# Another order of high parts, gates, hidden parts and products in the expert loop of a hybrid decoder kernel

## The chip, the cores and the metric

The kernel runs on one core of one Trainium2 chip. The metric is the device time of the whole program in microseconds (us). Three executions of the kernel before gave 2964.70, 2964.72 and 2966.57 us, median 2964.72. Engines in the profile: PE is TensorE (PEld its weight loads), DVE is VectorE, ACT is ScalarE, POOL is GpSimd, SP is SyncE, which issues the loads.

## The reference

The reference is a two-layer decoder trunk over 256 tokens of width 1024. Only its last part matters here, the mixture of experts of layer 1:

```python
def moe_swiglu(h, router, w_gate, w_up, w_down):
    logits = (h @ router).astype(jnp.float32)
    top_val, top_idx = lax.top_k(logits, TOP_K)          # 2 of 8
    top_p = jax.nn.softmax(top_val, axis=-1)
    gates = jnp.einsum('btk,btke->bte', top_p, jax.nn.one_hot(top_idx, N_EXPERTS, dtype=jnp.float32))
    out = jnp.zeros(h.shape, jnp.float32)
    for e in range(N_EXPERTS):
        out = out + gates[..., e:e + 1] * swiglu(h, w_gate[e], w_up[e], w_down[e])
```

with `swiglu(h, g, u, d) = (silu(h @ g) * (h @ u)) @ d` and a hidden width of 3584. Everything is float32.

## The kernel before

Everything ahead of the experts (two mixers with three branches each, two cross attentions, the dense feed-forward of layer 0) takes the first 2020 us and is not touched. Each engine runs its own instruction list in a fixed order that is written out by hand; engines wait for one another by counting semaphores.

**The expert loop.** Eight experts (`NE`), each in seven steps (`STEPS`) of 512 hidden columns: 56 steps, numbered n, with e the expert and f the step in it. The tokens of an expert are gathered into columns (a matmul by a selection mask), so a step works on as many columns as the expert has tokens, at least 96. Results are scattered back to the tokens by another matmul.

**Weights.** A step needs six pieces of 128 x 2048 float32 (1.049 MB): two of the gate matrix, two of the up matrix, two of the down matrix. SyncE loads each into one of six slots of `ring` (`load_moe`, line 613), in order, when the slot is free: that is when VectorE has made the low part of the piece six before (`w_lo`). A float32 product is made as three bf16 matmuls (`PASSES`), so each piece is split. ScalarE writes its high part in bf16 (`hi`, line 1989) once the load has landed and TensorE has finished with the high part made six pieces before (`part_free`). VectorE then writes the low part, the piece less its high part (`lo`, line 2680), and TensorE may use it.

**TensorE, per step n** (`moe`): `up(n, 0)`, the gate matrix, two halves of 48 matmuls (line 1368); side work at point 0; `up(n, 2)`, the up matrix, the same; side work at point 1; `down(n-1, 0)`, 48 matmuls (line 1385) of the step before; side work at point 2; `down(n-1, 1)`. Both `up` need both of their two pieces.

**Side work** uses bank 7 alone. `side_round` gives it by f and point: in f=1 and at point 0 of f=2 output columns of the expert before are turned to rows (`turned`, "y"); at point 1 of f=2 the weighted scatter mask is turned ("w"); from point 2 of f=2 to point 2 of f=3 the outputs are scattered ("s", line 1412); from f=4 to point 1 of f=6 the next expert's tokens are gathered ("g", line 1303). TensorE's next side work waits until bank 7 has been emptied: by ScalarE (lines 1995, 2030, 2038) for y, w and g, by VectorE (`scattered`, line 2695) for s. These evacuations stand in ScalarE's and VectorE's lists where `side(n, 0)`, `side(n, 1)` and `side(n, 2)` are.

**The hidden columns.** When half of `up(n, 0)` is done, ScalarE applies silu (`gate`, line 2004), once for each half. VectorE multiplies with the up result in PSUM (`product`, line 2688). ScalarE writes the high part of that (`hidden_hi`, line 2012), GpSimd the low part (line 1518), then `down` may start.

**Once an expert.** In f=1 ScalarE empties the four output banks (`outputs`, line 2021), which the turning of outputs waits for. In f=0 VectorE makes the next gather mask (`picked`, line 2670), in f=5 the scatter mask (`weighted`, line 2703).

Of the kernel before, what the change touches and what calls it, by code (L numbers as in the profile page):

```python
# [145 lines left out]
def build(nc, x, mem, consts, params, w_in, w2, a2, v1, v2, w_uq, w_uk, w_uv, w_qI, w_mix, xa_q, xa_kv, xa_o,  # L146
          ff_g, ff_u, ff_d, router, me_g, me_u, me_d, final_norm, v_first, out):
    ctx = ExitStack()
    with ctx:
# [306 lines left out]
        def used(n, phase):  # L456

            return (6 * n - 2 if n else 0) + 1 + phase

        def part_free(c):  # L460

            c -= FFN_BUFS
            n, i = (0, c) if c < 4 else ((c - 4) // 6 + 1, (c - 4) % 6)
            return used(n, (1, 1, 3, 3, 4, 5)[i])
# [1058 lines left out]
        def _(act):  # L1523
# [452 lines left out]
            def moe():  # L1976
# [3 lines left out]
                def hi():  # L1980

                    b = nff[0] % FFN_BUFS
                    act.wait_ge(S[f"slot{b}"], ffn_due[nff[0]])
                    nff[0] += 1
                    if made[0] >= FFN_BUFS:

                        act.wait_ge(S["mo_used"], part_free(made[0]))
                    made[0] += 1
                    sc.activation(w_parts[b][0], ring[:, b * FFN_SLOT:(b + 1) * FFN_SLOT], ACT.Copy).then_inc(S["w_hi"], 1)  # L1989
# [7 lines left out]
                def gate(q):  # L1997

                    act.wait_ge(S["mo_used"], used(q // 2, q % 2))
                    if q >= 4:  # L2000

                        act.wait_ge(S["mo_al"], q - 3)
                    b = (4 * (q // 2) + q % 2) % 3
                    sc.activation(sil[:, q % 4], bk(b).rearrange("p (a b) -> p a b", a=2), ACT.Silu).then_inc(S["silu"], 1)
# [9 lines left out]
                def outputs(e):  # L2014

                    act.wait_ge(S["mo_used"], used(STEPS * (e + 1), 5 if e < NE - 1 else 1))
                    if e:

                        act.wait_ge(S["mo_yb"], 4 * e)
                    for b in range(4):  # L2020
                        sc.activation(yT[:, 2 * b:2 * b + 2, :], bk(3 + b).rearrange("p (a b) -> p a b", a=2), ACT.Copy).then_inc(S["mo_y"], 1)
# [18 lines left out]
                def side(n, point):  # L2040

                    kind, e, r = side_round(n, point)
                    if kind == "g":
                        gathered(e, r)
                    if kind == "y":
                        turned(e, r)
                    if kind == "w":
                        weights_of_slots(e)
# [12 lines left out]
                for n in range(NE * STEPS):  # L2061
                    e, f = n // STEPS, n % STEPS
                    more = n < NE * STEPS - 1
                    if e and f == 1:
                        outputs(e - 1)
                    if n:
                        hi()
                        hi()
                    gate(2 * n)
                    if more:  # L2070
                        hi()
                    side(n, 0)
                    gate(2 * n + 1)
                    if more:
                        hi()
                    side(n, 1)
                    if more:
                        hi()
                    hidden_hi(2 * n)
                    if more:  # L2080
                        hi()
                    hidden_hi(2 * n + 1)
                    side(n, 2)
                hi()
                hi()
# [35 lines left out]
        def _(dve):  # L2121
# [551 lines left out]
            def moe():  # L2673

                def lo():

                    b = nff[0] % FFN_BUFS
                    nff[0] += 1
                    dve.wait_ge(S["w_hi"], nff[0])
                    v.tensor_tensor(w_parts[b][1], ring[:, b * FFN_SLOT:(b + 1) * FFN_SLOT], w_parts[b][0], ALU.subtract  # L2680
                                    ).then_inc(S["w_lo"], 1)

                def product(q):

                    dve.wait_ge(S["silu"], FF // P + q + 1)
                    dve.wait_ge(S["mo_used"], used(q // 2, 2 + q % 2))
                    b = (4 * (q // 2) + 2 + q % 2) % 3
                    v.tensor_tensor(sil[:, q % 4], bk(b).rearrange("p (a b) -> p a b", a=2), sil[:, q % 4], ALU.mult).then_inc(S["mo_act"], 1)  # L2688

                def scattered(e, r, o=7):  # L2690

                    t, h = r // 2, r % 2
                    dve.wait_ge(S["mo_sc"], 4 * e + r + 1)
                    x_ = xt[:, t, h * 512:(h + 1) * 512]
                    v.tensor_tensor(x_, bk(o), x_, ALU.add).then_inc(S["mo_x"], 1)

                def weighted(e):

                    if e:

                        dve.wait_ge(S["mo_gtr"], e)
                    for t in range(TT):
                        i = v.tensor_scalar(gpick[:, t, :], C("slot"), rm[:, t, e:e + 1], gates[:, t, e:e + 1], ALU.is_equal, ALU.mult)
                    i.then_inc(S["mo_GA"], 1)

                def side(n, point):

                    kind, e, r = side_round(n, point)
                    if kind == "s":
                        scattered(e, r)  # L2710

                v.tensor_copy(ident_b, C("ident")).then_inc(*c.inc("mo_xT"))
                lo()
                lo()
                route()
                places()
                for r in (1, 3, 5, 7):
                    dve.wait_ge(S["mo_g0"], r + 1)
                    k0 = 2 * (r % 4)
                    v.tensor_copy(xg[:, 0, r // 4, k0:k0 + 2, :], bk(r).rearrange("p (a b) -> p a b", a=2)).then_inc(S["mo_gat"], 1)  # L2720
                lo()
                lo()
                for n in range(NE * STEPS):
                    e, f = n // STEPS, n % STEPS
                    more = n < NE * STEPS - 1
                    if f == 0 and e < NE - 1:
                        picked(e + 1)
                    if f == 5:
                        weighted(e)
                    if n:  # L2730
                        lo()
                        lo()
                    side(n, 0)
                    product(2 * n)
                    if more:
                        lo()
                    product(2 * n + 1)
                    side(n, 1)
                    if more:
                        lo()  # L2740
                    side(n, 2)
                    if more:
                        lo()
                        lo()
                lo()
                lo()
                for r in range(4):
                    scattered(NE - 1, r, 4 + r % 3)
                dve.wait_ge(S["mo_x"], 4 * NE)
# [79 lines left out]
```

## Time and profile before

| what | value |
|---|---|
| median of three runs | 2964.72 us |
| the profiled execution, its own time | 2964.72 us |
| its span (first to last instruction) | 2962.5 us |
| busy in the span: PE, DVE, ACT, POOL | 2585.5, 1710.2, 1460.3, 359.0 us |
| expert loop, from the first to the last product | 2026.7 to 2927.7 us |
| mean granted TensorE clock | 0.957 of 2.4 GHz |

The page divides the span into 40 slices of 74 us. In the last twelve, the expert loop, DVE reads 9 (90% or more) and the loads run at 379 to 391 GB/s; the loop is bound by other things than the 2000 us before it, in which TensorE leads. Busy time of an engine says how long its instructions ran, not that it was what the others waited for.

### The profile page before, as it was taken

What the parts mean: (1) busy time and instruction counts of PE and PEld (TensorE: products, weight loads), DVE (VectorE), ACT (ScalarE), POOL (GpSimd) and SP (SyncE); (2) the same over time, 40 slices, a digit from 0 to 9 for tenths busy, and PEclk for the clock granted to TensorE, in tenths of its full rate; (3) what the DMA queues carried; (4) which work ended last, traced back from release to release, by engine and by line L of the source; (5) the groups of instructions that cost most, each with busy time, mean ns of one, the idle gap of its engine ahead of it and who ended that gap; (6) DMA issues with size and microseconds to landing.
All of it is one profiled execution on the core that took longest, in us unless ns stands there. A gap on an engine that the chain in (4) does not pass through costs nothing.

```text
span 2962.5 us, 67151 instructions
## 1 busy us (share of the span) xinstructions
PE 2585.5 (87%) x29799; PEld 2115.7 (71%) x29818; DVE 1710.2 (58%) x1990; ACT 1460.3 (49%) x1904; POOL 359.0 (12%) x180
## 2 busy tenths in 40 slices
PE   6988898899887989888988999787898898998987
PEld 5866666677565768666666777457888888888886
DVE  2445453244214542445463234128999999999996
ACT  2233334323223431333344232137889889889885
POOL 0000001000000000000001000002334232323232
PEclk9999998999999999999999999998999999999999
DMA  5411021123226634311121133237999999999995
GB/s 178 154 35 58 17 90 40 25 90 118 96 71 214 213 122 125 103 41 31 48 68 37 44 107 101 99 135 272 386 379 391 385 388 385 384 388 385 386 388 200
DMA packets 304032, 531.34 MB, mean 179 GB/s; under 512 B 18528, under 2 KB 145760, under 8 KB 303360
## 3 DMA queue, kind: packets, MB, share of 16 engines
q1 hardware_dynamic: 303600, 525.99, 50.4%
q8 instruction: 236, 3.87, 0.5%
q10 hardware_dynamic: 144, 1.05, 0.1%
q14 instruction: 52, 0.43, 0.0%
HBM read 524.91 MB, written 2.10 MB: 178 GB/s over the span
## 4 chain that ended last, share of the span: by engine, by line
PE 53%; DVE 31%; ACT 8%; issue 6%; DMA 1%; ACTq 0%; DVEq 0%; SPq 0%
DVE arena L2680 22%; PE bank L797 11%; PE bank L698 9%; PE bank L768 4%; PE bank L1268 4%; PE bank L1227 4%; PE bank L763 3%; PE bank L716 2%; DVE yacc L2688 2%; PE bank L1284 2%; PE bank L642 2%; PE bank L1016 1%; PE bank L1368 1%; ACT arena L1874 1%; PE bank L873 1%
## 5 line engine op out<-in xcount | busy, mean ns | idle before, releaser
L2680 DVE TENSOR_TENSOR arena<-ring,arena 128x2048 bf16<-128x2048 f32 x336 | 831.8, 2520 | 5.7 <-ACT arena L1989 5.7
L1989 ACT ACTIVATE arena<-ring 128x2048 bf16<-128x2048 f32 x336 | 639.7, 1910 | 95.6 <-PE bank L1368 24.4
L1368 PE MATMUL bank<-arena 128*128 128x0 bf16 x10752 | 491.3, 209 | 99.9 <-DVE arena L2680 92.2
L1368 PEld LDWEIGHTS bank<-arena 128*128 128x128 bf16 x10752 | 478.2, 100 | 114.7 <-DVE arena L2680 100.6
L797 PE MATMUL bank<-feat,ring 128*128 128x256 f32 x1664 | 434.3, 400 | 8.4 <-ACT ring L1554 2.3
L1518 POOL TENSOR_TENSOR arena<-yacc,arena 128x512 bf16<-128x512 f32 x112 | 301.1, 2700 | 1001.7 <-ACT arena L2012 1001.7
L797 PEld LDWEIGHTS bank<-feat,ring 128*128 128x128 f32 x1664 | 308.6, 196 | 87.1 <-issue 42.9
L1385 PEld LDWEIGHTS bank<-arena 128*128 128x128 bf16 x5376 | 238.1, 98 | 20.6 <-issue 18.4
L1385 PE MATMUL bank<-arena 128*128 128x0 bf16 x5376 | 245.3, 206 | 5.5 <-POOL arena L1518 2.7
L698 PE MATMUL bank<-feat,ring 128*128 128x256 f32 x1056 | 232.7, 384 | 5.6 <-issue 5.6
L698 PEld LDWEIGHTS bank<-feat,ring 128*128 128x128 f32 x1056 | 203.1, 193 | 35.3 <-issue 7.1
L1495 POOL TENSOR_TENSOR arena<-arena 64x512 f32<-64x512 f32 x16 | 23.1, 1443 | 1161.3 <-ACT arena L1656 980.2
L642 PE MATMUL bank<-cs,arena 128*128 128x128 f32 (+1 forms) x424 | 73.2, 311 | 80.6 <-DVE arena L2144 51.7
L1561 ACT ACTIVATE arena<-bank 128x256 f32<-128x256 f32 x120 | 46.0, 383 | 186.3 <-PE bank L698 88.5
L2192 DVE TENSOR_TENSOR arena<-bank,cs 128x256 f32<-128x256 f32 x144 | 61.2, 425 | 118.0 <-PE bank L763 71.8
L1268 PE MATMUL bank<-arena 128*128 128x256 bf16 x1056 | 119.0, 275 | 10.2 <-DVE arena L2577 10.2
L642 PEld LDWEIGHTS bank<-cs,arena 128*128 128x128 f32 (+1 forms) x424 | 55.3, 160 | 95.3 <-issue 39.1
L1268 PEld LDWEIGHTS bank<-arena 128*128 128x128 bf16 x1056 | 104.2, 99 | 25.6 <-issue 10.6
L768 PE MATMUL bank<-arena 64*64 64x128 f32 (+1 forms) x1536 | 103.7, 277 | 6.6 <-ACT arena L1575 4.2
L763 PEld LDWEIGHTS bank<-arena 64*64 64x64 f32 x1280 | 47.8, 141 | 81.6 <-issue 43.6
L763 PE MATMUL bank<-arena 64*64 64x64 f32 x1280 | 56.9, 231 | 55.4 <-ACT arena L1575 32.4
L1561 ACT ACTIVATE ring<-bank 128x256 f32<-128x256 f32 x50 | 19.2, 383 | 162.5 <-PE bank L698 162.5
(353 smaller groups left out, 3426.7 us busy)
## 6 DMA issues: line engine op xcount, KB each, us to landing
ring<-in_moe_w_gate SPq DMA_DIRECT2D x112, 1024.0 KB, 8.2
ring<-in_moe_w_up SPq DMA_DIRECT2D x112, 1024.0 KB, 7.8
ring<-in_moe_w_down SPq DMA_DIRECT2D x112, 1024.0 KB, 8.2
ring<-in_w_in SPq DMA_DIRECT2D x76, 1024.0 KB, 5.1
ring<-in_xa_w_kv SPq DMA_DIRECT2D x16, 1024.0 KB, 5.4
ring<-in_ffn_w_gate SPq DMA_DIRECT2D x11, 1024.0 KB, 5.4
ring<-in_ffn_w_up SPq DMA_DIRECT2D x11, 1024.0 KB, 5.5
ring<-in_ffn_w_down SPq DMA_DIRECT2D x11, 1024.0 KB, 6.7
```

Of the source, the lines that this page charges most:

```text
L642: return tr_(o, i_, C("ident")[0:i_.shape[0], 0:i_.shape[0]])
L698: m = mm(o, w[:, k, j * P:(j + 1) * P], src[:, k, :], start=k == 0, stop=k == kt - 1)
L763: m = mm(quarter(bk(2 + i), q)[p_], vu[p_, q, 0:64], w[p_, b % 2, 64 * q:64 * q + 64], start=False, stop=True, skip_group_check=True)
L768: m = mm(bk4(4 + i)[p_, q, f], w[p_, b % 2, 64 * q:64 * q + 64], vu[p_, q, f], start=False, stop=True, skip_group_check=True)
L797: m = mm(o, w[:, k, j * P:(j + 1) * P], src[:, k, :], start=k == 0, stop=k == KT - 1)
L1227: m = mm(bk(4 + 2 * h + t), src[:, 4 * half + k, t * P:(t + 1) * P], w[:, k, :], start=half == 0 and k == 0, stop=half == 1 and k == 3)
L1268: m = mm(bk(b, col, T), w[wi][:, k, j * P:(j + 1) * P], feat_parts[xi][:, k, :], start=n == 0 and k == 0, stop=n == 2 and k == KT - 1)
L1368: m = mm(o, w[k // 4][wi][:, k % 4, col:col + P], xg[:, e % 2, xi, k, :].shape_from_register(width[e % 2]), start=i == 0 and k == 0, stop= ...
L1385: m = mm(o, w[wi][:, j, d * P:(d + 1) * P], act_parts[xi][:, 2 * (pair % 4) + j, :].shape_from_register(width[e % 2]), start=f == 0 and h ...
L1518: nc.gpsimd.tensor_tensor(act_parts[1][:, pair, :], sil[:, q % 4], act_parts[0][:, pair, :], ALU.subtract).then_inc(S["mo_al"], 1)
L1989: sc.activation(w_parts[b][0], ring[:, b * FFN_SLOT:(b + 1) * FFN_SLOT], ACT.Copy).then_inc(S["w_hi"], 1)
L2680: v.tensor_tensor(w_parts[b][1], ring[:, b * FFN_SLOT:(b + 1) * FFN_SLOT], w_parts[b][0], ALU.subtract).then_inc(S["w_lo"], 1)
```

## The change

Two orders are written anew, in `moe` of ScalarE and `moe` of VectorE. No operation, wait or buffer is added or removed. The lists of TensorE, GpSimd and SyncE are the same.

```diff
@@ ScalarE
                     more = n < NE * STEPS - 1
+                    if n:
+                        hi()
                     if e and f == 1:
                         outputs(e - 1)
+                    gate(2 * n)
                     if n:
                         hi()
-                        hi()
-                    gate(2 * n)
+                    gate(2 * n + 1)
+                    side(n, 0)
                     if more:
                         hi()
-                    side(n, 0)
-                    gate(2 * n + 1)
-                    if more:
-                        hi()
-                    side(n, 1)
-                    if more:
                         hi()
                     hidden_hi(2 * n)
                     if more:
                         hi()
                     hidden_hi(2 * n + 1)
+                    side(n, 1)
+                    if more:
+                        hi()
                     side(n, 2)
@@ VectorE
                     more = n < NE * STEPS - 1
+                    if n:
+                        lo()
+                        lo()
                     if f == 0 and e < NE - 1:
                         picked(e + 1)
                     if f == 5:
                         weighted(e)
-                    if n:
-                        lo()
-                        lo()
-                    side(n, 0)
+                    side(n, 0)
+                    if more:
+                        lo()
                     product(2 * n)
                     if more:
                         lo()
@@
                     side(n, 1)
                     if more:
                         lo()
+                        lo()
                     side(n, 2)
-                    if more:
-                        lo()
-                        lo()
```

ScalarE's list in one step with gathers at all three points (f=5 of the first expert), before, from the second hi of the step to its end (L1989 hi, L2004 gate, L1995 evacuation of a gather, L2012 hidden part):

```order
L1989 ACTIVATE arena<-ring 128x2048 [waits mo_used,slot0]
L2004 ACTIVATE yacc<-bank 128x512 [waits mo_al,mo_used]
L1989 ACTIVATE arena<-ring 128x2048 [waits mo_used,slot1]
L1995 ACTIVATE arena<-bank 128x512 [waits mo_g0]
L2004 ACTIVATE yacc<-bank 128x512 [waits mo_al,mo_used]
L1989 ACTIVATE arena<-ring 128x2048 [waits mo_used,slot2]
L1995 ACTIVATE arena<-bank 128x512 [waits mo_g0]
L1989 ACTIVATE arena<-ring 128x2048 [waits mo_used,slot3]
L2012 ACTIVATE arena<-yacc 128x512 [waits mo_used,mo_act]
L1989 ACTIVATE arena<-ring 128x2048 [waits mo_used,slot4]
L2012 ACTIVATE arena<-yacc 128x512 [waits mo_used,mo_act]
L1995 ACTIVATE arena<-bank 128x512 [waits mo_g0]
```

The same step with the change, from its first hi on:

```order
L1989 ACTIVATE arena<-ring 128x2048 [waits mo_used,slot5]
L2004 ACTIVATE yacc<-bank 128x512 [waits mo_al,mo_used]
L1989 ACTIVATE arena<-ring 128x2048 [waits mo_used,slot0]
L2004 ACTIVATE yacc<-bank 128x512 [waits mo_al,mo_used]
L1995 ACTIVATE arena<-bank 128x512 [waits mo_g0]
L1989 ACTIVATE arena<-ring 128x2048 [waits mo_used,slot1]
L1989 ACTIVATE arena<-ring 128x2048 [waits mo_used,slot2]
L2012 ACTIVATE arena<-yacc 128x512 [waits mo_used,mo_act]
L1989 ACTIVATE arena<-ring 128x2048 [waits mo_used,slot3]
L2012 ACTIVATE arena<-yacc 128x512 [waits mo_used,mo_act]
L1995 ACTIVATE arena<-bank 128x512 [waits mo_g0]
L1989 ACTIVATE arena<-ring 128x2048 [waits mo_used,slot4]
```

The evacuation of point 1 moved from ahead of both hidden parts to behind them, the one of point 0 behind the second gate, and the first gate from behind two hi to behind one.

VectorE's list around f=5 of the first expert, before (L2680 lo, L2688 product, L2703 scatter mask; the first row of three lo ends f=4):

```order
L2680 TENSOR_TENSOR arena<-ring,arena 128x2048 [waits w_hi] x3
L2703 TENSOR_SCALAR arena<-cs,arena,gates 128x256 x2
L2680 TENSOR_TENSOR arena<-ring,arena 128x2048 [waits w_hi] x2
L2688 TENSOR_TENSOR yacc<-bank,yacc 128x512 [waits mo_used,silu]
L2680 TENSOR_TENSOR arena<-ring,arena 128x2048 [waits w_hi]
L2688 TENSOR_TENSOR yacc<-bank,yacc 128x512 [waits mo_used,silu]
L2680 TENSOR_TENSOR arena<-ring,arena 128x2048 [waits w_hi] x5
```

and with the change, the same place (of the first four lo two end f=4):

```order
L2680 TENSOR_TENSOR arena<-ring,arena 128x2048 [waits w_hi] x4
L2703 TENSOR_SCALAR arena<-cs,arena,gates 128x256 x2
L2680 TENSOR_TENSOR arena<-ring,arena 128x2048 [waits w_hi]
L2688 TENSOR_TENSOR yacc<-bank,yacc 128x512 [waits mo_used,silu]
L2680 TENSOR_TENSOR arena<-ring,arena 128x2048 [waits w_hi]
L2688 TENSOR_TENSOR yacc<-bank,yacc 128x512 [waits mo_used,silu]
L2680 TENSOR_TENSOR arena<-ring,arena 128x2048 [waits w_hi] x5
```

Both products stand one lo later than before.

## Rows read from the trace of the kernel before

**Rows 1.** The page: span and busy times of the engines.

```profile
span 2962.5 us, 67151 instructions
PE 2585.5 (87%) x29799; PEld 2115.7 (71%) x29818; DVE 1710.2 (58%) x1990; ACT 1460.3 (49%) x1904; POOL 359.0 (12%) x180
```

**Rows 2.** Busy time by stretch; PEclk is the granted clock.

```profile
core 0: us, PE busy (x) PEld busy (x) DVE busy (x) ACT busy (x) POOL busy (x), PEclk, DMA share, GB/s
2136.00:2928.00 792.00, 705.46 (x14364) 658.23 (x14370) 790.07 (x443) 691.03 (x594) 260.85 (x95) 0.99 1.03 384
```

**Rows 3.** The instructions of line 2688: shortest, median, longest, first and last start.

```profile
L2688 DVE TENSOR_TENSOR yacc<-bank,yacc x112: 673/678/692, 2026.7 to 2927.7; 128x512 f32<-128x512 f32 x112
```

**Rows 4.** Timeline, 2429 to 2447 us: start, length, engine, line, count, idle before.

```profile
2429.82 6.68 DVE L2680 TENSOR_TENSOR arena<-ring,arena 128x2048 bf16<-128x2048 f32 x3
2436.43 0.68 DVE L2688 TENSOR_TENSOR yacc<-bank,yacc 128x512 f32<-128x512 f32 x1
2437.03 2.28 DVE L2680 TENSOR_TENSOR arena<-ring,arena 128x2048 bf16<-128x2048 f32 x1
2439.52 0.60 PE L1303 MATMUL bank<-arena 128*128 128x256 bf16 x4
2439.95 2.20 PE L1385 MATMUL bank<-arena 128*128 128x0 bf16 x48
2442.21 4.24 PE L1368 MATMUL bank<-arena 128*128 128x0 bf16 x96
2442.29 0.62 ACT L2012 ACTIVATE arena<-yacc 128x512 bf16<-128x512 f32 x1
2442.81 0.59 ACT L1995 ACTIVATE arena<-bank 128x512 bf16<-128x512 f32 x1
2443.29 3.71 ACT L1989 ACTIVATE arena<-ring 128x2048 bf16<-128x2048 f32 x2
2445.19 3.25 DVE L2680 TENSOR_TENSOR arena<-ring,arena 128x2048 bf16<-128x2048 f32 x1
2446.89 0.59 ACT L2004 ACTIVATE yacc<-bank 128x512 f32<-128x512 f32 x1
```

**Rows 5.** Groups and waits, 2080 to 2800 us: busy, mean ns, idle before; total, times, longest.

```profile
L2680 DVE TENSOR_TENSOR arena<-ring,arena 128x2048 bf16<-128x2048 f32 x264 | 654.5, 2523 | 1.9 <-ACT arena L1989 1.9
L1989 ACT ACTIVATE arena<-ring 128x2048 bf16<-128x2048 f32 x264 | 503.0, 1911 | 72.1 <-DMA ring<-in_moe_w_up 19.4 <-DMA ring<-in_moe_w_down 15.9 <-DMA ring<-in_moe_w_gate 15.1
PE bank L1368 <- DVE arena L2680: 69.2, 48, 2.8
```

**Rows 6.** Loads in the same stretch: bandwidth in 40 slices, and its mean.

```profile
GB/s 392 381 374 391 392 381 355 390 394 394 391 385 388 379 387 385 382 393 392 383 393 376 393 383 392 375 386 380 391 385 395 395 380 383 376 389 390 392 383 394
DMA packets 116781, 277.89 MB, mean 386 GB/s; under 512 B 4209, under 2 KB 4209, under 8 KB 116664
```

**Rows 7.** Timeline at the last products: VectorE, then ScalarE.

```profile
2927.05 1.28 DVE L2688 TENSOR_TENSOR yacc<-bank,yacc 128x512 f32<-128x512 f32 x2
2927.76 1.23 ACT L2012 ACTIVATE arena<-yacc 128x512 bf16<-128x512 f32 x2 [4.18 <-DVE yacc L2688]
```

**Rows 8.** Timeline: a scatter with the group behind it, and output evacuations.

```profile
2422.41 2.20 PE L1385 MATMUL bank<-arena 128*128 128x0 bf16 x48
2424.58 1.98 PE L1412 MATMUL bank<-feat,arena 128*128 128x512 f32 x4
2426.40 2.20 PE L1385 MATMUL bank<-arena 128*128 128x0 bf16 x48
2147.99 2.04 ACT L2021 ACTIVATE arena<-bank 128x512 f32<-128x512 f32 x4
```

**Rows 9.** TensorE behind a wait of 2.75 us, and the stretch it falls in.

```profile
2492.45 5.84 PE L1368 MATMUL bank<-arena 128*128 128x0 bf16 x96 [2.75 <-DVE arena L2680]
2492.48:2495.90 3.42, 3.42 (x44) 3.42 (x45) 3.42 (x2) 3.42 (x5) 0.89 (x1) 0.50 1.04 388
```

## The prediction

> **What bounds the kernel now.** I read the page's busy times first, then the stretch in which the change lies. The profiled execution has a span of 2962.5 us and took 2964.72 us, which is also the median of the runs shown, so times from the trace are added to 2964.7 without scaling [rows 1]. The change touches only the loop over 8 experts with 7 steps each (56 steps), so nothing before about 2020 us can move. Between 2136 and 2928 us VectorE is busy 790 of 792 us, ScalarE 691, TensorE 705, GpSimd 261, at a granted TensorE clock of 0.99, that is 2.4 GHz nearly throughout [rows 2]. The step length comes from the products (line 2688): two a step, 112 in all, the first at 2026.7 and the last at 2927.7 us. That is 901 us over 55 steps and one more product, 16.4 us a step [rows 3].
>
> VectorE has six low-part subtractions (lo, line 2680) a step. They start 2.20 us apart when nothing disturbs them (6.68 us for three, the last one lasting 2.28) [rows 4]. Two of them a step are longer, 3.25 us, when GpSimd's subtraction (line 1518) takes its turn: 0.97 us each [rows 4]. The rest of VectorE's step is two products of 0.68 us, 0.60 apart. So 6 x 2.20 + 2 x 0.60 + 2 x 0.97 = 16.3 us: VectorE alone fills the step. Its waiting for ScalarE's high parts (hi, line 1989) is 1.9 us in 720, while ScalarE waits for loads in three rows of 15 to 19 us [rows 5]. The loads run at 386 GB/s, with parts of the stretch at 395 [rows 6]. A step loads six pieces of 1.049 MB, 6.29 MB: 16.3 us at 386 GB/s, 15.9 at 395. So VectorE is the bound, and the loads stand just behind it.
>
> **What the change does to each engine.** No instruction is added or removed. I write P for the end of a step's second product, and count everything from one P to the next.
>
> VectorE alone: both products move one lo later, so from P there follow two lo, then three lo of the next step, product, lo, product. Two lo now stand before the picked and weighted masks. Without waits that is again 6 x 2.20 + 2 x 0.60 = 14.4 us plus GpSimd's turns. One of these turns can now fall beside the second product: the first hidden part ends while the lo in front of that product runs. Such a turn costs 0.97 - 0.60 = 0.4 us in place of 0.97, so VectorE alone would need 14.4 + 0.4 + 0.97 = 15.8 us.
>
> ScalarE, however, loses its lead. Count the hi and lo of a step from 3 to 8 (1 and 2 are made ahead). Before, the first product stood behind lo 4 and the hidden part that waits for it behind hi 7: ScalarE could be three ahead. Now they stand behind lo 5 and hi 6: one. And the evacuation of bank 7 at point 1 (side 1), which stood ahead of both hidden parts, now stands behind the second one, which waits for P. TensorE cannot start its side work at point 2 until side 1 has emptied bank 7, and its second down product stands behind that, and the next step's up product behind that, and the first gate of the next step waits for half of that. Behind this gate stand five of the step's six hi, and VectorE is ahead of none of them. This closes a ring, P to P:
>
> - hidden part: both end 0.66 us behind their products where ScalarE was waiting (2928.99 against 2928.33); what follows it can start 0.52 + 0.05 = 0.57 after P [rows 7]
> - side 1: 0.59 us, plus 0.05 to reach TensorE: 0.64 [rows 4]
> - gather at point 2: 0.60 us, 0.48 to the next group (transposes of the same place about the same) [rows 4]
> - second down product: 2.20 us with its drain, 2.04 to the next group [rows 4]
> - half of the up product (4.24 us with its drain, 4.04 without): 2.02 + 0.04 = 2.06 [rows 4]
> - gate 0.54, hi 1.81 (3.71 us for two), second gate 0.48, side 0 0.48, hi 1.91 + 0.06 = 1.97 [rows 4, 5]
> - lo 2.20, product 0.60, lo 2.20, product 0.68 [rows 4]
>
> The sum is 0.57 + 0.64 + 0.48 + 2.04 + 2.06 + 0.54 + 1.81 + 0.48 + 0.48 + 1.97 + 2.20 + 0.60 + 2.20 + 0.68 = 16.75 us, 0.95 more than VectorE alone would need. Nothing of it is beside anything else. VectorE's own work from P (two lo with GpSimd's turns, 5.8 us, and a third, 8.0) ends before the hi that the fourth lo needs (8.2).
>
> By kind of step (f is the step in the expert; each number is for the P-to-P that ends in step f):
> - f=2 and f=6: the ring, 16.8 and 16.75.
> - f=5: 16.85. The weighted masks (0.65 us) stand behind the fourth lo and hide most of the wait.
> - f=3: the side work is the scatter, 1.82 us to the next group in place of 0.48 [rows 8], and VectorE adds 0.60 at point 0 and the wait moves behind it: 18.1.
> - f=4: TensorE's scatter at point 2 of the step before waits for VectorE's addition at point 1, which is 0.6 behind P instead of the evacuation: 17.8.
> - f=1: no ring, since step 0 has no side work. But the four output evacuations (2.04 us [rows 8]) now stand behind one hi instead of ahead of all: 0.57 + 2 x 1.81 + 2.04 + 0.48 + 1.81 + 0.48 + 0.48 + 1.97 + 5.68 = 17.1, I take 17.2.
> - f=0: side work at point 2 of f=6 is empty, so VectorE alone with its two masks, 15.8 + 0.55 = 16.4.
>
> An expert in the middle needs 17.2 + 16.8 + 18.1 + 17.8 + 16.85 + 16.75 + 16.4 = 119.9 us against 7 x 16.4 = 114.8: 5.1 more, 30.6 for six experts. The first expert has no output and scatter work. Its first four steps can only gain, down to about 16.1 (between the loads' 15.9 and today's 16.3), 114.4 in all: -0.4. The last has no gathers: 17.2 + 16.8 + 18.1 + 17.3 + 16.5 = 85.9 against 82.0, +3.9. Step 0 has one lo more before its second product (about +2 us), the last step one fewer (-1). Sum: +35 us. The bounds of this sum: if the ring closes nowhere, VectorE's 15.8; if every step behaves as f=3, 18.1.
>
> **TensorE's clock.** The ring makes TensorE wait in one lump. At f=2, 4 and 5 its first down product ends about 14.9 us after P and the gather can start at 16.75 + 1.2: a wait of 3.0 us; at f=1 some 4.8 us. In today's trace TensorE waits 48 times for lo, at most 2.8 us [rows 5]. After the longest of them (2.75 us idle before 2492.45) the granted clock was 0.50, 1.2 GHz, in the following stretch, and the up product took 5.84 us instead of 4.24: 1.6 us more [rows 9]. With the mean clock at 0.99 most waits of about 2 us go unpunished. The new waits fall in 4 steps of six experts and 2 of each outer one, 28 in all, and the work behind them is the ring itself, so the 1.6 us are not hidden. Bounds: nothing, or 28 x 1.6 = 45 us. The nearest row is the one of 2.75 us, which paid; the short ones mostly did not; I take two thirds, 30 us.
>
> The Trainium skill ("TensorE: Matmul & The Clock Gate", section "HAM oscillation — how this bites in real kernels") says that a wait recurring in every tile makes TensorE restart at its low clock every single tile. By that rule the term would be the whole 45 us and the time 3045; this trace shows recurring waits of 2 us that mostly kept 2.4 GHz, so I do not take it whole.
>
> **Sum.** 2964.7 + 35 + 30 = 3030 us.
>
> **Rivals.**
> - *The ring costs less, or the clock stays up.* If no wait costs clock, 3000 us; if also half of the stalls vanish because ScalarE has a lead that I do not see, 2982. For: TensorE waits of about 2 us keep the clock at 0.99 today. Against: the one wait near 3 us. This is my mechanism with its term mis-sized; 22 in 100.
> - *Every wait costs clock*, and f=3 and f=4 too: 3045 to 3055; 15 in 100.
> - *Faster: GpSimd's turn hides beside the product.* Place: the lo/product boundary before P. Price: 0.6 us a step less on VectorE, 55 x 0.57 = 31 us, of which the loads leave 55 x (16.4 - 15.9) = 27: 2938 us. It decides if ScalarE stays ahead of VectorE, that is, if TensorE's side work at point 2 does not wait for side 1. For: VectorE has no idle time, GpSimd's turns are 1.9 us of each step. Against: side 1 behind the second hidden part. 7 in 100. The Trainium skill ("SBUF — State Buffer", section "SBUF: two separate sides") has the rule behind it: the port pair that VectorE and GpSimd share is an exclusive lock, taken by a VectorE operation with two SBUF inputs, which the product, with one input in PSUM, is not; the 3.25 against 2.28 us of the lo agree.
> - *No change.* VectorE's gain of 0.6 a step against the ring's loss in four of seven steps, with no clock loss and the stalls only half as long: 2965; 5 in 100.
>
> **How the numbers follow.** My forecast with 51, cheaper 22, dearer 15, faster 7, no change 5. A difference within 0.2% (6 us) can't be told from none. The range of the likeliest case is 3005 to 3050; with a good part of its neighbours it becomes 2985 to 3055, which leaves about 8 in 100 above and 12 below. Slower by over 0.2%: 88, same 5, faster 7.
>
> **What would show it.** In the profile after: VectorE busy clearly under 100% in the expert loop, its idle time before line 2680 ended by ScalarE's line 1989, some 0.9 us a step; TensorE's side work at point 2 (lines 1303, 1412 and 642) waiting for ScalarE's evacuations (1995, 2030, 2038) instead of TensorE waiting for lo; the step near 17 us or above; loads under 386 GB/s and landing sooner; TensorE's mean clock in the loop at 0.93 to 0.95. Two lo a step at 3.25 us would become fewer. I am wrong if VectorE stays at 99%, if TensorE's waits at point 2 are short, or if the time is under 2985.

## The result and the profile after

The changed kernel takes 3020.05 us, median of four runs (3012.88 to 3020.87), against 2964.71 us before. The ratio is 1.0184, with a 95% interval of 1.0172 to 1.0196: 1.8% slower. 3030 us was forecast.

The page of the kernel after, its head and the three groups that answer to the ones read before (engine, line, shapes, count; busy us, mean ns; idle time before, and what ended it):

```profile
span 3017.8 us, 67151 instructions
...
PE 2599.6 (86%) x29799; PEld 2135.1 (71%) x29818; DVE 1691.3 (56%) x1990; ACT 1452.7 (48%) x1904; POOL 353.8 (12%) x180
...
L2680 DVE TENSOR_TENSOR arena<-ring,arena 128x2048 bf16<-128x2048 f32 x336 | 813.9, 2441 | 81.9 <-ACT arena L1989 81.9
L1989 ACT ACTIVATE arena<-ring 128x2048 bf16<-128x2048 f32 x336 | 630.4, 1907 | 0.0
...
L1518 POOL TENSOR_TENSOR arena<-yacc,arena 128x512 bf16<-128x512 f32 x112 | 296.5, 2647 | 1060.2 <-ACT arena L2012 1060.2
```

The same 67151 instructions run, and VectorE is busy 19 us less. A lo took 2441 ns in the mean; the page of the kernel before has 2520 in the same row. GpSimd's turns now fall partly beside a product and partly in VectorE's idle time, and the second counts for more: E2 below, with turns beside the product and little idle time, has 2499 ns. Against that VectorE now waits 81.9 us for ScalarE's hi, where the page before has 5.7. The stretch that [rows 2] and [rows 3] showed, after (busy time by stretch, then the products, last the bandwidth of the loads):

```profile
2136.00:2928.00 792.00, 671.74 (x13389) 633.96 (x13392) 723.43 (x411) 644.76 (x564) 240.68 (x90) 0.96 1.01 362
L2688 DVE TENSOR_TENSOR yacc<-bank,yacc x112: 673/683/692, 2029.6 to 2983.5; 128x512 f32<-128x512 f32 x112
DMA packets 115972, 275.90 MB, mean 363 GB/s; under 512 B 4179, under 2 KB 4179, under 8 KB 115856
```

VectorE was busy 790 of 792 us and is now busy 723. The granted clock fell from 0.99 to 0.96. The loads fell from 386 GB/s [rows 6] to 363: they wait for VectorE, not the other way. The products span 953.9 us instead of 901.0, and the first starts 2.9 us later: together the whole difference of the spans, 55.3 us, within 0.5 us.

Who waited for whom in 2080 to 2840 us (total, times, longest):

```profile
ACT arena L2012 <- DVE yacc L2688: 77.7, 87, 2.4
DVE arena L2680 <- ACT arena L1989: 64.5, 91, 2.1
ACT yacc L2004 <- PE bank L1368: 61.9, 30, 2.6
PE bank L1303 <- ACT arena L1995: 42.0, 13, 4.4
PE bank L1412 <- ACT arena L2038: 18.8, 6, 3.2
PE bank L642 <- ACT feat L2030: 18.2, 6, 3.0
PE bank L1368 <- DVE arena L2680: 14.7, 14, 1.7
```

These are the links of the ring, sorted by their size. In the ring's order they are: product to hidden part, hidden part and evacuation to the side work of TensorE (three rows, by its kind), up product to gate, hi to lo. TensorE's old wait for lo, 69.2 us [rows 5], has shrunk to 14.7.

One turn of the ring in the timeline, from f=4 to f=5 of the fourth expert:

```profile
2464.68 0.63 ACT L2012 ACTIVATE arena<-yacc 128x512 bf16<-128x512 f32 x1 [0.37 <-DVE yacc L2688]
2465.21 0.58 ACT L1995 ACTIVATE arena<-bank 128x512 bf16<-128x512 f32 x1
2465.85 1.02 PE L1303 MATMUL bank<-arena 128*128 128x256 bf16 x4 [3.10 <-ACT arena L1995]
2466.66 3.45 PE L1385 MATMUL bank<-arena 128*128 128x0 bf16 x48
2469.95 4.24 PE L1368 MATMUL bank<-arena 128*128 128x0 bf16 x96
2472.19 0.60 ACT L2004 ACTIVATE yacc<-bank 128x512 f32<-128x512 f32 x1 [2.31 <-PE bank L1368]
2472.68 1.90 ACT L1989 ACTIVATE arena<-ring 128x2048 bf16<-128x2048 f32 x1
2474.48 0.59 ACT L2004 ACTIVATE yacc<-bank 128x512 f32<-128x512 f32 x1
2474.62 2.29 DVE L2680 TENSOR_TENSOR arena<-ring,arena 128x2048 bf16<-128x2048 f32 x1 [2.05 <-ACT arena L1989]
```

VectorE's product ended at 2464.64. The first three rows each begin within 0.1 us of the end of what they wait for. The down group and the up product follow in TensorE's own order. The first gate begins when half of the up product is done, the hi behind the gate, and the lo when that hi ends. The group of 48 down matmuls takes 3.45 us here; it is 2.20 in [rows 4]. One step later the wait is as long and the group is not slowed:

```profile
2484.36 0.61 PE L1303 MATMUL bank<-arena 128*128 128x256 bf16 x4 [3.18 <-ACT arena L1995]
2484.81 2.20 PE L1385 MATMUL bank<-arena 128*128 128x0 bf16 x48
```

The mean granted clock in these two stretches is 0.59 and 1.00 (the columns of [rows 2]). The first is a mean over a stretch that was mostly at the low level, 0.50 or 1.2 GHz:

```profile
2465.85:2470.00 4.15, 4.15 (x54) 3.91 (x55) 3.73 (x2) 4.03 (x3) 2.37 (x1) 0.59 1.01 336
2484.36:2488.00 3.64, 3.64 (x80) 3.59 (x81) 3.22 (x2) 3.64 (x3) 2.38 (x1) 1.00 1.05 369
```

**The step times.** From the end of one step's second product (line 2688) to that of the next, medians over the experts 2 to 7, worked out from the product rows of each trace. A range stands where they differ by more than 0.3 us. "Forecast" is the prediction's without its clock term.

| kernel | f=0 | f=1 | f=2 | f=3 | f=4 | f=5 | f=6 |
|---|---|---|---|---|---|---|---|
| before | 16.87 (16.9-17.2) | 15.85 (15.7-16.5) | 16.34 | 16.94 | 15.98 | 16.99 | 15.84 (14.8-16.0) |
| forecast | 16.4 | 17.2 | 16.8 | 18.1 | 17.8 | 16.85 | 16.75 |
| after | 16.27 | 16.99 | 18.33 | 18.29 | 17.65 | 18.52 | 16.83 |
| E1 | 16.27 | 16.99 | 15.74 | 16.95 | 17.65 | 16.39 | 15.75 |
| E2 | 16.27 | 15.75 | 15.75 (15.7-16.3) | 16.94 | 16.57 | 16.98 | 15.75 |
| E3 | 16.27 | 15.75 (15.7-16.1) | 15.83 (15.7-16.7) | 17.79 (17.1-21.3) | 16.99 | 16.39 | 15.74 |
| E4 | 16.28 | 17.00 | 16.87 (16.9-18.5) | 18.29 | 17.65 | 16.91 | 17.08 (16.8-17.5) |
| E5 | 16.27 | 16.34 | 15.74 | 16.95 | 16.57 | 16.39 | 15.75 |
| E6 | 16.45 | 15.75 | 18.35 (18.1-18.4) | 20.08 | 17.44 | 18.08 | 16.68 |
| E7 | 16.27 | 16.02 | 15.84 (15.7-17.3) | 18.38 (17.5-19.2) | 17.22 | 16.38 | 17.09 (15.7-17.2) |
| E8 | 16.27 | 16.10 (16.0-16.8) | 15.75 | 16.95 | 16.57 | 16.39 | 15.74 |
| E9 | 16.27 | 16.02 | 15.74 | 17.61 (17.5-18.0) | 17.22 | 16.39 | 16.67 (15.7-18.5) |
| E10 | 16.28 | 16.99 | 17.47 (15.9-17.5) | 18.94 (17.3-19.0) | 17.65 | 17.50 (16.4-17.5) | 17.38 (15.8-17.4) |

### The profile page after: what moved, and what is told of

Its sections match the earlier page's. It is cut to its first block, busy times and chain, and to the rows that moved or that the text cites. A ratio compares the mean times of both kernels' runs of the same rounds, so it can differ in the third digit from the quotient of the medians.

```text
span 3017.8 us, 67151 instructions
## 1 busy us (share of the span) xinstructions
PE 2599.6 (86%) x29799; PEld 2135.1 (71%) x29818; DVE 1691.3 (56%) x1990; ACT 1452.7 (48%) x1904; POOL 353.8 (12%) x180
## 4 chain that ended last, share of the span: by engine, by line
PE 64%; DVE 16%; ACT 12%; issue 7%; DMA 0%; ACTq 0%; POOL 0%; DVEq 0%; SPq 0%
PE bank L797 11%; PE bank L698 9%; DVE arena L2680 8%; PE bank L1368 6%; PE bank L1385 4%; PE bank L768 4%; PE bank L1268 4%; PE bank L1227 4%; ACT arena L1989 4%; PE bank L763 3%; PE bank L716 2%; PE bank L642 2%; PE bank L1412 2%; PE bank L1284 2%; DVE yacc L2688 2%
## 5 line engine op out<-in xcount | busy, mean ns | idle before, releaser
L2680 DVE TENSOR_TENSOR arena<-ring,arena 128x2048 bf16<-128x2048 f32 x336 | 813.9, 2441 | 81.9 <-ACT arena L1989 81.9
L1989 ACT ACTIVATE arena<-ring 128x2048 bf16<-128x2048 f32 x336 | 630.4, 1907 | 0.0
L1368 PE MATMUL bank<-arena 128*128 128x0 bf16 x10752 | 489.0, 209 | 42.8 <-DVE arena L2680 32.6
L1368 PEld LDWEIGHTS bank<-arena 128*128 128x128 bf16 x10752 | 478.7, 99 | 49.0 <-DVE arena L2680 35.7
L1385 PEld LDWEIGHTS bank<-arena 128*128 128x128 bf16 x5376 | 254.9, 102 | 15.8 <-issue 10.5
L1385 PE MATMUL bank<-arena 128*128 128x0 bf16 x5376 | 260.2, 212 | 1.2 <-DVE arena L2680 1.1
L1268 PEld LDWEIGHTS bank<-arena 128*128 128x128 bf16 x1056 | 104.1, 99 | 25.7 <-issue 10.7
L2012 ACT ACTIVATE arena<-yacc 128x512 bf16<-128x512 f32 x112 | 70.6, 630 | 107.2 <-DVE yacc L2688 107.2
```

The costliest lines, as they stand in the source:

```text
L1268: m = mm(bk(b, col, T), w[wi][:, k, j * P:(j + 1) * P], feat_parts[xi][:, k, :], start=n == 0 and k == 0, stop=n == 2 and k == KT - 1)
L1368: m = mm(o, w[k // 4][wi][:, k % 4, col:col + P], xg[:, e % 2, xi, k, :].shape_from_register(width[e % 2]), start=i == 0 and k == 0, stop= ...
L1385: m = mm(o, w[wi][:, j, d * P:(d + 1) * P], act_parts[xi][:, 2 * (pair % 4) + j, :].shape_from_register(width[e % 2]), start=f == 0 and h ...
```

## The experiments

The theory was the ring: with side 1 behind the second hidden part, each step's second product waits, through TensorE and the gates, for the one before. The rivals were that ScalarE's smaller lead costs in general, that VectorE's late product costs, and that the clock is a bystander.

**E1. Side 1 ahead of the hidden parts again** (changed kernel, ScalarE's `moe`):

```diff
+                    side(n, 1)
                     hidden_hi(2 * n)
                     if more:
                         hi()
                     hidden_hi(2 * n + 1)
-                    side(n, 1)
                     if more:
                         hi()
```

> The changed kernel with one statement of ScalarE moved back: the evacuation of bank 7 at point 1 stands ahead of both hidden parts again. Ring theory (side 1 behind the second hidden part closes the ring product, hidden part, side 1, gather, down, up, gate, hi, lo, product): the ring opens, steps f=2 to f=6 fall to VectorE's own work (15.75 us, plus 0.6 per scatter addition or mask), only f=1 keeps 17.0 because the outputs stand behind one hi; TensorE's waits at point 2 and with them the low clock vanish. An expert then takes about 114.7 us against 122.9, the time is 2960 to 2970 us. Rival (what costs is the lead of ScalarE in general: gates behind one hi instead of two, hidden part one hi ahead instead of three): most of the loss stays, 3000 to 3020 us.

Measured 2970.07 us, 1.0018 (1.0009 to 1.0028) of before: 50 of the 55 us are gone with one statement. f=2, 5 and 6 fall to VectorE's own 15.7 to 16.4 us. TensorE's wait of 42.0 us ahead of the gathers is gone, and VectorE's wait for hi is down to 11.7 us in 2080 to 2800 us:

```profile
DVE arena L2680 <- ACT arena L1989: 11.7, 24, 0.6
PE bank L1303 <- issue: 1.7, 1, 1.7
```

f=1 (the outputs behind one hi) stays at 16.99, as expected. f=4 stays at 17.65, which the expectation did not have: in that step TensorE waits for VectorE's scatter addition (1.31 us), not for side 1 of ScalarE. With the old gates as well (E2) it takes 16.57.

**E2. VectorE's new order alone**, with ScalarE's list of before (the VectorE half of the change's diff).

> VectorE's list of the changed kernel with ScalarE's list of the kernel before. Ring theory: side 1 stands ahead of the hidden parts, no ring; GpSimd's first turn falls beside the second product, so VectorE's ordinary step is 15.75 instead of 16.34 us; with masks and scatter additions about 113.5 us an expert against 115: 2950 to 2957 us, if the loads (15.74 us a step were seen in the changed kernel) follow. Rival (the loads are the bound behind VectorE): 2963 to 2966 us. Rival (a late product alone is harmful): above 2975 us.

Measured 2956.19 us, 0.9970 (0.9959 to 0.9982): faster than before. The ordinary step is 15.75 us instead of 16.34, so the late product is a gain by itself, and the loads follow.

**E3. ScalarE's new order alone**, with VectorE's list of before.

> ScalarE's list of the changed kernel with VectorE's list of the kernel before. Ring theory: side 1 is behind the second hidden part, but the second product comes one lo earlier, so the same ring has 2.2 us less in it (about 14.5 us against a step of 16.34) and does not close; VectorE keeps its two full turns of GpSimd: 2963 to 2970 us. Rival (ScalarE's order costs by itself): 2990 us or more.

Measured 2968.39 us, 1.0018 (1.0008 to 1.0028). The time is inside the expectation, the way to it is not: the ordinary step fell to 15.74 us here too, since the earlier hidden part lets GpSimd's turn fall beside the second product. f=3, between 17.1 and 21.3 us, and f=4, 16.99 us instead of 15.98, give that back. Neither half of the change costs much; the two together cost 55 us.

**E4. TensorE's wait filled** (changed kernel; the matmuls' result is never read):

```diff
                     if n:
                         down(n - 1, 0)
+                    if n and n % STEPS in (1, 2, 4, 5) and side_round(n, 2)[0] is not None:
+                        busy_work(n)
                     side(n, 2)
```

`busy_work` waits, as the next up product does, for its bank, and issues 48 matmuls of the expert's columns by the identity.

> The changed kernel, with 48 matmuls by the identity (about 2 us at the high clock, result never read) on TensorE ahead of the side work at point 2 in f=1, 2, 4 and 5, where it waits 3 to 4.5 us for ScalarE. Clock theory (1.5 us of the step f=2 and 1.7 of f=5 are the up and down products at 1.2 GHz behind that wait): no low stretch of the clock there any more, f=2 and f=5 at 16.8 us, 14 steps x 1.6 = 22 us less, 2996 to 3002 us. Rival (these steps are long for another reason, the clock is a bystander): 3018 to 3025 us.

Measured 3008.18 us, 1.0142 (1.0125 to 1.0159): 12 us less than the changed kernel, not 22. Where no low clock was seen, f=2 fell to 16.87 and f=5 to 16.91 us, the ring's sum; two steps with f=2 in experts 2 to 7 still had it, at 18.48, and so had the one with f=5 in the first expert. The same turn of the ring as shown above now reads:

```profile
2464.90 0.61 PE L1303 MATMUL bank<-arena 128*128 128x256 bf16 x4 [1.06 <-ACT arena L2006]
2465.34 2.20 PE L1394 MATMUL bank<-arena 128*128 128x0 bf16 x48
2467.38 4.24 PE L1368 MATMUL bank<-arena 128*128 128x0 bf16 x96
2469.62 0.60 ACT L2015 ACTIVATE yacc<-bank 128x512 f32<-128x512 f32 x1 [0.70 <-PE bank L1368]
2470.12 1.90 ACT L2000 ACTIVATE arena<-ring 128x2048 bf16<-128x2048 f32 x1
2472.05 2.29 DVE L2691 TENSOR_TENSOR arena<-ring,arena 128x2048 bf16<-128x2048 f32 x1 [0.43 <-ACT arena L2000]
```

The down group is back at 2.20 us, and VectorE's wait at the end is 0.43 us instead of 2.05: 1.62 us for the clock, 0.43 for the ring. Besides the three steps that kept the low level, two things that the expectation did not have make up the rest. f=6 became longer, 17.08 instead of 16.83 in the median and 18.1 in the first expert. And in the profiled execution the loop began 2.8 us later, by the start of the first lo, before any of the extra matmuls ran.

**E6. VectorE's new order, ScalarE's old one with side 1 alone moved late:**

```diff
-                    side(n, 1)
                     if more:
                         hi()
                     hidden_hi(2 * n)
                     if more:
                         hi()
                     hidden_hi(2 * n + 1)
+                    side(n, 1)
                     side(n, 2)
```

> VectorE's new order, ScalarE's old order with only side 1 moved behind the second hidden part. Ring theory: with both gates behind two hi the ring from the second product back to itself is hidden 0.57, side 1 0.64, side work 0.48, down 2.04, half an up 2.06, gate 0.54, one hi 1.97, lo, product, lo, product 5.68 = 14.0 us, under VectorE's own 15.75: it does not close, 2953 to 2962 us. Rival (the late side 1 costs wherever the gates stand, since TensorE's side work waits for it): steps of 18.3 us with the low clock, 2985 us or more.

Measured 3017.28 us, 1.0168 (1.0154 to 1.0182): as slow as the changed kernel. This expectation missed, and the rival's number came. The ring closes through a link that my sum had left out. A hi also waits until TensorE has finished with the high part it overwrites. In this order the third hi of the step stands between the two gates and needs the whole up product, not half of it. The timeline of E6 from f=5 to f=6:

```profile
2482.65 0.62 ACT L2012 ACTIVATE arena<-yacc 128x512 bf16<-128x512 f32 x1
2483.17 0.59 ACT L1995 ACTIVATE arena<-bank 128x512 bf16<-128x512 f32 x1
2483.82 0.61 PE L1303 MATMUL bank<-arena 128*128 128x256 bf16 x4 [2.96 <-ACT arena L1995]
2484.26 2.20 PE L1385 MATMUL bank<-arena 128*128 128x0 bf16 x48
2486.30 4.24 PE L1368 MATMUL bank<-arena 128*128 128x0 bf16 x96
2490.64 1.91 ACT L1989 ACTIVATE arena<-ring 128x2048 bf16<-128x2048 f32 x1 [1.50 <-PE bank L1368]
2492.59 2.29 DVE L2680 TENSOR_TENSOR arena<-ring,arena 128x2048 bf16<-128x2048 f32 x1 [0.68 <-ACT arena L1989]
2497.59 0.69 DVE L2688 TENSOR_TENSOR yacc<-bank,yacc 128x512 f32<-128x512 f32 x1
```

The second hidden part ends 1.68 us behind its product, not 0.66, because a hi stands ahead of it. From the product's end, 2481.59, to 2498.28 it is 2.23 to the side work, 2.48 to the up product, 4.34 to the hi, 1.95 to the lo and 5.69 to the next product's end: 16.69 us, what the table has for f=6. So the gates behind one hi are not needed for the ring. With VectorE's late product and the rest of ScalarE's old order, the late side 1 is enough. The old place of the hidden parts has its share in that: they stand behind one hi more than in the changed kernel, which is why 2.23 us pass up to the side work and not 0.57 + 0.64 = 1.21. The total is as high as the changed kernel's also because the low level came in f=2, f=3 and f=5 of every expert from the second to the seventh; in the changed kernel f=3 never had it.

**E7. The changed kernel with the gates later** (behind two and three hi):

```diff
+                    if n:
+                        hi()
                     gate(2 * n)
-                    if n:
+                    if more:
                         hi()
                     gate(2 * n + 1)
                     side(n, 0)
                     if more:
                         hi()
-                        hi()
```

> The changed kernel with one pair moved on ScalarE: the gates stand behind two and three hi instead of one and two (hi, outputs, hi, gate, hi, gate, side 0, hi, hidden, hi, hidden, side 1, hi). All else, the late side 1 and the hidden part one hi ahead of its product included, stays as in the changed kernel. Ring theory: the hi of the fourth and one of those for the fifth lo leave the ring, 14 us, not closed; f=2, f=5 and f=6 near 15.75 to 16.4, f=1 near 16.1, f=4 under 17.65: 2955 to 2965 us. Rival (side 1 is the whole cause): 3000 us or more.

Measured 2981.56 us, 1.0052 (1.0039 to 1.0066), between the two theories and outside both of their ranges. With the link from E6 the ring is 0.57 + 0.64 + 0.48 + 2.04 + 4.08 + 1.97 + 5.68 = 15.46 us. That is 0.3 under VectorE's 15.75, so it does not close at 2.4 GHz. With 1.6 us for the clock it is 17.1. f=6 has these two values: 15.74 in the one expert of the six where no low clock was seen, and 16.96 to 17.18 in the five where it was.

**E9. The same with TensorE's wait filled** as in E4.

> e7_early_his_late_side1 with 48 matmuls by the identity (about 2 us, result never read) on TensorE in its wait ahead of the side work at point 2 (f=1, 2, 4, 5). In e7 the ring, now over a whole up product, sums to 15.5 us at 2.4 GHz, under VectorE's 15.75, and steps with f=2 and f=6 were 15.74 us where no low clock was seen and 17.1 to 17.3 where it was. Clock theory: the low stretches behind these waits go, f=2 and f=6 stay at 15.75, f=3 at 17.5: 2960 to 2969 us. Rival (the ring, not the clock, makes them 17.1): 2978 us or more.

Measured 2969.36 us, 1.0013 (1.0003 to 1.0024), 12 us less than E7, just above the expected range. f=2 is 15.74 in every one of the experts. f=6 is not: 15.7 to 18.5, without any low clock. In its longest case TensorE itself stood idle 1.18 us between the last two extra matmuls with no releaser that the trace shows, and twice 0.62 to 0.65 us in an up product. The extra matmuls are not needed for such pauses: in the expert loop E2 has 22 of them over 0.4 us, up to 1.93 us, E9 24 and the changed kernel none. What causes them stays open.

**E10. A dose: side 1 one place earlier**, between the two hidden parts:

```diff
                     hidden_hi(2 * n)
                     if more:
                         hi()
+                    side(n, 1)
                     hidden_hi(2 * n + 1)
-                    side(n, 1)
```

> The changed kernel with the evacuation at point 1 one place earlier on ScalarE: between the two hidden parts, behind a hi, in place of behind both. Ring theory, a dose: side 1 no longer waits for the second product but for the first plus one hi, 0.57 + 1.81 = 2.38 us behind a product that is 2.8 us earlier, so TensorE's side work comes 1.0 us sooner. Each step the ring sets loses 1.0 us: f=6 from 16.83 to about 15.8, f=5 and f=2 from 18.5 and 18.3 to 17.3 where the low clock stays and 15.8 to 16.4 where the shorter wait no longer brings it, f=3 to 17.3; f=1 and f=4 stay at 17.0 and 17.65. 2975 to 2995 us. Rival (any side 1 behind a hidden part costs the same): 3015 us or more.

Measured 2998.01 us, 1.0096 (1.0074 to 1.0118), with single executions between 2987 and 3007 us: just above the expected range. The wait ahead of the gather is 2.10 us instead of 3.10, and f=6 is 15.83 us where the clock stayed up, 1.0 less than in the changed kernel; f=3 is 17.29 without the low clock (18.29). f=5 takes 17.50 us with the low clock and 16.39 without, f=2 17.47 and 15.87. So the ring's part of the expectation held. The clock's part did not: the waits, most of them now of about 2 us, brought the low level in 5 of 6 steps with f=2 and in 4 of 6 each with f=3, f=5 and f=6, 17 of 24, where the longer waits of the changed kernel had brought it in 12 of 24. f=3 and f=6 with the low level (18.9 and 17.4 us) are longer than they are there. The timeline of such a case:

```profile
2459.36 0.61 PE L1303 MATMUL bank<-arena 128*128 128x256 bf16 x4 [2.10 <-ACT arena L1995]
2459.73 1.90 ACT L1989 ACTIVATE arena<-ring 128x2048 bf16<-128x2048 f32 x1
2459.81 3.58 PE L1385 MATMUL bank<-arena 128*128 128x0 bf16 x48
```

**E5. Faster than both: hidden parts behind side 1, one hi earlier than in E2:**

```diff
                     side(n, 1)
-                    if more:
-                        hi()
                     hidden_hi(2 * n)
                     if more:
                         hi()
                     hidden_hi(2 * n + 1)
+                    if more:
+                        hi()
                     side(n, 2)
```

> VectorE's new order, ScalarE's old order except that both hidden parts stand one hi earlier (side 1, hidden, hi, hidden, hi in place of side 1, hi, hidden, hi, hidden). Aim: a version faster than both kernels. With VectorE's order alone, steps f=4 and f=5 took 16.57 and 16.99 us because the first hidden part came a hi too late in f=4 (10.70 us after the step's start) for GpSimd's turn to fall beside the second product. Turn theory: here that turn is caught in every step, f=5 falls to 16.4, f=4 to about 16.4, while f=1 may rise from 15.75 to 16.3 because ScalarE waits for the second product ahead of the outputs: 2950 to 2957 us. Rival (ScalarE's smaller lead costs in other steps too): 2960 to 2970 us.

Measured 2956.93 us, 0.9968 (0.9956 to 0.9980). f=5 fell from 16.98 to 16.39 and f=1 rose from 15.75 to 16.34, as expected; f=4 stayed at 16.57, where 16.4 was expected. In sum it equals E2.

**E8. E5 with E2's places in f=0 alone.**

> The order of e5_hidden_behind_side1, but in step f=0 alone both hidden parts stand one hi later, as in e2_vector_order_only, so that ScalarE is ahead when the four output evacuations come. If the two orders' step times add up as read (f=1 at 15.75 from e2, f=5 at 16.4 from e5, the others alike), an expert takes 113.4 us against 114.0 in both: 4 us less, 2951 to 2954 us. Rival (the stall moves to the next step): 2956 to 2958 us, no better than either.

Measured 2955.93 us, 0.9963 (0.9950 to 0.9977), between the two expectations. f=1 came to 16.10 and not to 15.75, so the two orders' step times do not simply add. E2, E5 and E8 can't be told apart by these intervals. Each is 0.3% faster than the kernel before and 2% faster than the changed one; E2 is the smallest edit: keep VectorE's half of the change and drop ScalarE's.

## Why the prediction came out as it did

**The bound before, and VectorE's own gain: right.** E2 shows it alone: 15.75 us a step was forecast as 15.8, for 16.34 before, and the mean lo is shorter, 2499 ns. The Trainium skill ("SBUF — State Buffer", section "SBUF: two separate sides") calls the port pair of VectorE and GpSimd an exclusive lock that an operation with two SBUF inputs takes; this trace agrees: GpSimd's turns lengthen the lo by 0.37 us behind a product and by 0.97 elsewhere [rows 4]. The first case in the timeline of the changed kernel:

```profile
2482.48 0.68 DVE L2688 TENSOR_TENSOR yacc<-bank,yacc 128x512 f32<-128x512 f32 x1
2483.08 2.65 DVE L2680 TENSOR_TENSOR arena<-ring,arena 128x2048 bf16<-128x2048 f32 x1
```

**The ring's size: right in the sum.** Without the clock the steps were forecast at 119.9 us an expert. Measured without the low clock they are 16.27 + 16.99 + 16.87 + 18.29 + 17.65 + 16.91 + 16.83 = 119.8 us, f=2 and f=5 from E4. E1 shows that side 1 behind the hidden parts is necessary for it.

**The ring's closing: told too narrowly.** I put it on the first gate, with five hi behind it. In the changed kernel that is the path that ends last. But E6 shows that the whole up product and the hi that waits for it close the ring as well, with the old gates and the old places of the hidden parts. In E7, with the hidden parts one hi earlier, the same path comes to 15.46 us and stays open. The prediction had left out the release of the high parts, which is why my expectation for E6 missed by 55 us.

**The clock: the mechanism right, the term too large.** I took two thirds of 28 waits at 1.6 us, 30 us; the two thirds were a choice, worked out from nothing. What was measured: 14 of them cost, those in f=1 and f=4 (they lengthen the following step, f=2 and f=5), by 18.33 - 16.87 = 1.46 and 18.52 - 16.91 = 1.61 us, together 7 x 1.46 + 7 x 1.61 = 21.5 us. The waits in f=2 and f=5 are as long (18.8 us for six, and 3.18 us) and cost nothing in any expert. The wait in f=1 was 3.04 us in experts 2 to 7, not the 4.8 of the prediction. The 21.5 in place of 30 is most of the 10 us by which the forecast was high. The rule cited there from the Trainium skill ("TensorE: Matmul & The Clock Gate", section "HAM oscillation — how this bites in real kernels"), a cold start in every tile, would have made 45 us; here it held for every second of the waits.

A low stretch also has to lie on the ring to cost anything. In experts 2 to 7 another wait in f=1, 2.61 us for the evacuation of the outputs (line 2021), was followed by the low level too. In the eighth expert the same wait was not. f=1 took 16.99 us in all seven.

**Small terms.** The first four steps took 15.75 us each, not 16.1 (1.4 us less): the loads followed at that pace. From the start of the first lo to the end of step 0's second product it took 33.3 us instead of 31.1, so step 0 cost 2.2 us where 2 were forecast; the other 0.7 us of the later first product lie before the loop. The last step cost 0.3 us more where 1 less was forecast.

**The other rivals.** The faster outcome was a real one with its condition unmet: E2 meets it. Its price was put at 27 us and came to 9. The forecast gave every step the same gain. In the table E2 gains 0.6 us in f=0 and f=2 only, next to nothing in f=1, f=3, f=5 and f=6 (f=1 and f=6 had taken under 16 us before), and loses 0.6 in f=4. The mean clock of 0.96 in the loop was above the 0.93 to 0.95 that I named.

## What to carry to other kernels

Where an engine is busy nearly all the time, a chain of waits through its neighbours can become longer than its own work without any engine doing more. Before moving an instruction behind a wait, list who waits for that instruction, and follow the list until it ends or comes back to the start. If it comes back, add up the durations around the loop; the step cannot be shorter than that sum, however little each engine is busy. Include the waits that free buffers, since one of these closed the loop in E6, where the path over the data alone summed to 14.0 us.

## What the runs showed of the hardware

- Waits of TensorE of the same length had two outcomes that repeated in every expert: 3.10 us, then 1.2 GHz and a group of 3.45 us; 3.18 us, then 2.4 GHz and a group of 2.20 us. In E10 a wait of 2.10 us was followed by the low level in four experts and not in two others, and in the kernel before one of 1.93 us was, while two other waits of 1.93 us were not. A shorter wait was no safeguard: 17 of 24 waits of mostly 2.0 to 2.2 us in E10, against 12 of 24 of 3.0 to 3.2 us in the changed kernel. What decides between the outcomes is left open. The wait of 1.93 us that was followed by the low level, in the timeline of the kernel before:

```profile
2689.42 5.84 PE L1368 MATMUL bank<-arena 128*128 128x0 bf16 x96 [1.93 <-DVE arena L2680]
```
- The loads of the kernel before were not quite at their limit: over 2040 to 2886 us E2 moved 389 GB/s against 386. Four steps of 15.75 us in a row use 6.29 MB each, 399 GB/s, but the loads delivered 382 GB/s in the 63 us of the first four in E2 and in the changed kernel; the rest had been loaded ahead.
- Two halves of a change that were each nearly harmless alone (E2 0.9970, E3 1.0018) gave 1.0184 together.
